# Order of the short products and the decay of the own block in the prefix of a hybrid trunk layer

### What does this kernel compute?

```python
def ssd_scan(x, dt, A, Bm, Cm):
    a = jnp.moveaxis(jnp.cumsum(dt * A.reshape(G, hpg), axis=2), 2, -1)
    dtx = x.astype(jnp.float32) * dt[..., None]
    decay_in = jnp.exp(jnp.where(causal, a[..., :, None] - a[..., None, :], -jnp.inf))
    cb = jnp.einsum('bctgn,bcsgn->bcgts', Cm, Bm)
    y_diag = jnp.einsum('bcghts,bcsghp->bctghp', cb[:, :, :, None] * decay_in, dtx)
    decay_out = jnp.moveaxis(jnp.exp(a[..., -1:] - a), -1, 2)
    states = jnp.einsum('bcsgn,bcsghp->bcghpn', Bm, dtx * decay_out[..., None])
    ...
    y_off = jnp.einsum('bctgn,bcghpn->bctghp', Cm, prev) * jnp.moveaxis(jnp.exp(a), -1, 2)[..., None]
    return (y_diag + y_off).reshape(b, L, H, P)

def ssd_mixer(z, xbc, dt_raw, ...):
    xbc = jax.nn.silu(causal_conv(xbc, conv_w) + conv_b)   # four taps
    xs, Bm, Cm = jnp.split(xbc, [SSM_D_INNER, SSM_D_INNER + gn], axis=-1)
    dt = jax.nn.softplus(dt_raw + dt_bias)
    A = -jnp.exp(a_log)
    y = ssd_scan(xs, dt, A, Bm, Cm) + d_skip[:, None] * xs
    ...

def reference(x, ...):
    h = rms_norm(x, norm_mix_g)
    q, k, v, z, xbc, dt_raw, g_att, g_ssm = jnp.split(h @ w_in, offsets, axis=-1)
    ...
```

### What does the change do?

The c tiles leave the alternation. Their weights go to the staging area, their results to banks of their own (three side by side in `sums`, one in `small`), three of them convolved as one batch on VectorE. The small products of the step sizes (`turn_dt`, `sum_steps`) are issued in the middle of a wide tile. The decay exponents of the own block are no longer products: one more small product gives the running sums of the steps as rows by head, these are stored to a scratch tensor in HBM, read back for each group spread over all 128 partitions, and GpSimd subtracts the running sum of the other position and takes the minimum with zero; ScalarE then takes one exponential for each group. `spread_steps`, `segments` and `segment_decays` are gone.

```diff
--- before.py
+++ after.py
...
 REL_BUCKETS = 32
-TILES = [("b", 0), ("b", 1), ("b", 2), ("c", 0), ("c", 1), ("b", 3), ("c", 2), ("c", 3)] + [("x", j) for j in range(X_TILES)]
-X_AT = 2 * GROUPS
-CONV_TILES = len(TILES)
-SPLIT = [n for n, (kind, _) in enumerate(TILES) if kind != "c"]
+TILES = [("b", g) for g in range(GROUPS)] + [("x", j) for j in range(X_TILES)] + [("c", g) for g in range(GROUPS)]
+X_AT = GROUPS
+WIDE = GROUPS + X_TILES
 WARM_UP = 28
-EVACUATE_NEXT = {2: 2, 5: 1}
 C_COLS = P + TAPS - 1
 HALO_COLS = 2 * P
-TURN_B = {2: (0, 1), 5: (2,), X_AT: (5,)}
...
-            for n in range(RAW, CONV_TILES):
-                if is_c(n - RAW):
-                    sp.wait_ge(product, n - RAW + 1)
-                else:
-                    sp.wait_ge(low, order(n - RAW) + 1)
+            for n in range(RAW, RAW + 2):
+                sp.wait_ge(low, n - RAW + 1)
+                load(n)
+            for g in range(GROUPS):
+                sp.wait_ge(a_low, KD - DEPTH + g + 1)
+                sp.wait_ge(squared, KD - DEPTH + g + 1)
+                at = (WIDE + g) * P
+                sp.dma_start(staging[:, g, :], a["w_xbc"][at:at + P, :]).then_inc(c_in[g], 16)
+            for n in range(RAW + 2, WIDE):
+                sp.wait_ge(low, n - RAW + 1)
                 load(n)
             sp.wait_ge(rest_used, 1)
             for c in range(stream.PLACES):
                 if c == stream.PLACES // 2:
-                    sp.wait_ge(product, CONV_TILES)
+                    sp.wait_ge(product, WIDE)
                 stream.load(sp, a["w_stream"], c)
...
+            pool.wait_ge(own_sum_kept, 1)
+            pool.dma_start(own_sum_dram, own_sum_rows).then_inc(own_sum_stored, 16)
+            pool.wait_ge(own_sum_stored, 16)
+            for g in range(GROUPS):
+                if g >= 2:
+                    pool.wait_ge(within_made, TILES_PER_GROUP * (g - 1))
+                    pool.wait_ge(decay_ready, g - 1)
+                part, heads = decay[:, g % 2, :, :], slice(HEADS_PER_GROUP * g, HEADS_PER_GROUP * (g + 1))
+                rows = bass.AP(own_sum_dram.tensor, HEADS_PER_GROUP * g * P, [[0, P], [P, HEADS_PER_GROUP], [1, P]])
+                pool.dma_start(part, rows).then_inc(own_sum_in, 16)
+                pool.wait_ge(own_sum_in, 16 * (g + 1))
+                link(pool.tensor_tensor(part, part, own_sum[:, heads].unsqueeze(2).to_broadcast([P, HEADS_PER_GROUP, P]),
+                                        ALU.subtract))
+                pool.tensor_scalar(part, part, 0.0, None, ALU.min).then_inc(spans_ready, 1)
         @block.tensor
         def _(pe):
             def multiply_block(n, k, w, h, start, stop):
                 for half in two:
-                    mm = pe.matmul(bank(n)[:, half * HALF:(half + 1) * HALF], w[:, order(n) % 2, k * P:(k + 1) * P],
+                    mm = pe.matmul(bank(n)[:, half * HALF:(half + 1) * HALF], w[:, n % 2, k * P:(k + 1) * P],
                                    h[:, k, half * HALF:(half + 1) * HALF], start=start, stop=stop)
                 return mm
...
+            def multiply(n, half_way=None):
                 pe.wait_ge(evacuated, n - 1)
-                if is_c(n):
-                    pe.wait_ge(raw_in[n % RAW], 16 * (n // RAW + 1))
+                pe.wait_ge(low, n + 1)
+                for k in range(KD):
+                    if k == KD // 2 and half_way is not None:
+                        half_way()
+                    multiply_input(n, k)
+            def c_out(g):
+                return flat(sums[:, :, :])[:, g * C_COLS:(g + 1) * C_COLS] if g < GROUPS - 1 else small[:, 0:C_COLS]
+            def multiply_c(g):
+                pe.wait_ge(c_in[g], 16)
+                if g == 0:
                     pe.wait_ge(halo_made, 1)
-                    for k in range(KD):
-                        mm = pe.matmul(bank(n)[:, 0:C_COLS], w_raw[:, n % RAW, k * P:(k + 1) * P],
-                                       halo_h[:, k, HALO_COLS - C_COLS:], start=(k == 0), stop=(k == KD - 1))
-                    mm.then_inc(product, 1)
-                    return
-                pe.wait_ge(low, order(n) + 1)
+                    pe.wait_ge(dt_rows_ready, 1)
+                if g == GROUPS - 1:
+                    pe.wait_ge(dt_asked, 1)
                 for k in range(KD):
-                    multiply_input(n, k)
+                    mm = pe.matmul(c_out(g), staging[:, g, k * P:(k + 1) * P], halo_h[:, k, HALO_COLS - C_COLS:],
+                                   start=(k == 0), stop=(k == KD - 1))
+                mm.then_inc(c_product, 1)
             def turn_tile(n):
                 pe.wait_ge(silued, n + 1)
                 if 0 < n <= X_AT:
-                    pe.wait_ge(b_kept, order(n))
+                    pe.wait_ge(b_kept, n)
                 elif n > X_AT:
                     pe.wait_ge(skipped, n - X_AT)
...
             def sum_steps():
                 pe.wait_ge(steps_ready, 1)
+                pe.wait_ge(c_evacuated, 2)
                 earlier = OWN * SSM_HEADS
                 pe.matmul(small[:, 0:earlier], const.later, flat(step[:, 0:OWN, :]), start=True, stop=False)
                 pe.matmul(small[:, 0:earlier], const.ones, flat(after[:]), start=False, stop=True)
-                pe.matmul(small[:, earlier:earlier + SSM_HEADS], const.upto, step[:, OWN, :],
+                pe.matmul(small[:, earlier:earlier + SSM_HEADS], const.upto, step[:, OWN, :], start=True, stop=True)
+                pe.matmul(small[0:SSM_HEADS, 2 * P:3 * P], step[:, OWN, :], const.upto,
                           start=True, stop=True).then_inc(steps_summed, 1)
             def multiply_cb():
-                pe.wait_ge(silued, X_AT)
+                pe.wait_ge(b_own_kept, GROUPS)
+                pe.wait_ge(c_silued, 2)
                 for g in range(GROUPS):
                     mm = pe.matmul(sums[:, g, :], b_own[:, g, :], c_own[:, g, :], start=True, stop=True)
                 mm.then_inc(cb_made, 1)
-            def segments(g, r):
-                n = 2 * g + r
-                pe.wait_ge(steps_spread, g + 1)
-                if n == 0:
-                    pe.wait_ge(decays_out, 1)
-                else:
-                    pe.wait_ge(segments_read, n)
-                if r == 0 and g >= 2:
-                    pe.wait_ge(off_added, g - 1)
-                pe.matmul(small[:, :], const.later, steps_in[:, 4 * r:4 * r + 4, :].rearrange("p a b -> p (a b)"),
-                          start=True, stop=True).then_inc(segments_made, 1)
             def sum_tile(j):
...
                 for c in range(OWN):
                     pe.matmul(sums[:, slot, :], b_nat[:, c, g, :], x_scaled[:, j % 2, c, :],
                                    start=(c == 0), stop=(c == OWN - 1))
-                pe.wait_ge(decay_ready, 2 * g + 2)
+                pe.wait_ge(decay_ready, g + 1)
                 for h in two:
                     mm = pe.matmul(sums[:, 2 + slot, 64 * h:64 * h + 64],
                                    decay[:, g % 2, 2 * (j % TILES_PER_GROUP) + h, :],
             def read_state(g):
                 pe.wait_ge(state_kept, TILES_PER_GROUP * (g + 1))
-                pe.wait_ge(segments_read, min(2 * g + 4, 2 * GROUPS))
+                if g == 0:
+                    pe.wait_ge(decays_out, 1)
+                else:
+                    pe.wait_ge(off_added, g)
                 pe.matmul(small[:, :], c_own[:, g, :], state[:, g % 2, :], start=True, stop=True).then_inc(off_made, 1)
...
             raise_clock()
             multiply_as_it_comes()
             multiply_dt()
-            for n in range(2, CONV_TILES + 3):
-                if n < CONV_TILES - 1:
+            multiply(2, half_way=turn_dt)
+            turn_tile(0)
+            for g in range(GROUPS - 1):
+                multiply_c(g)
+            multiply(3)
+            turn_tile(1)
+            multiply_c(GROUPS - 1)
+            turn_tile(2)
+            multiply(X_AT, half_way=sum_steps)
+            turn_tile(3)
+            multiply_cb()
+            for n in range(X_AT + 1, WIDE + 3):
+                if n < WIDE - 1:
                     multiply(n)
-                elif n == CONV_TILES - 1:
+                elif n == WIDE - 1:
                     multiply_last()
-                elif n == CONV_TILES:
+                elif n == WIDE:
                     keys_and_values(0)
-                elif n == CONV_TILES + 1:
+                elif n == WIDE + 1:
                     keys_and_values(1, range(KD // 2))
-                if n == 2:
-                    turn_dt()
-                for b in TURN_B.get(n, ()):
-                    turn_tile(b)
-                if X_AT <= n - 1 < CONV_TILES:
+                if n - 1 < WIDE:
                     turn_tile(n - 1)
-                if n == X_AT:
-                    sum_steps()
-                    multiply_cb()
-                if X_AT <= n - 2 < CONV_TILES:
+                if X_AT <= n - 2 < WIDE:
                     sum_tile(n - 2 - X_AT)
```

(192 more changed lines are left out.)

39 lines of the change are left out of this document (10 added, 29 removed).

### What did one profiled run look like?

One profiled execution on the slowest core, in us unless ns is written; L12 is line 12 of the kernel. 1 busy time (PEld: TensorE's weight loads), 2 busy tenths in 40 slices (PEclk: granted clock), 3 DMA queues, 4 the chain that ended last, 5 costly groups with the idle time before them and its releaser, 6 DMA issues. The chain is left out here.

```text
span 949.3 us, 10175 instructions; the slowest of 8 cores (935.2 to 949.3 us)
## 1 busy us (share of the span) xinstructions
PE 783.2 (83%) x3092; PEld 516.2 (54%) x3092; DVE 569.2 (60%) x1011; ACT 303.5 (32%) x507; POOL 176.2 (19%) x169
## 2 busy tenths in 40 slices
PE   8998999999999989889985569576877768666677
PEld 7677788888888746656864224232343324222225
DVE  6476576675765626658956555455656565575544
ACT  7234431322313135688621202121121212222323
POOL 0306000000000000000003132333343333333230
PEclk9989999999999999899988688889797988889899
DMA  8603201101100669955998899999999999999991
GB/s 247 181 5 108 71 23 45 45 23 45 35 11 1 182 215 299 308 221 209 320 342 273 312 321 330 341 340 338 335 331 331 334 337 328 333 329 320 339 331 45
DMA packets 30806, 210.81 MB, mean 222 GB/s; under 512 B 4416, under 2 KB 6032, under 8 KB 10912
## 3 DMA queue, kind: packets, MB, share of 16 engines
q0 software_dynamic: 19200, 135.93, 43.0%
q1 hardware_dynamic: 11408, 74.23, 23.8%
q10 hardware_dynamic: 144, 0.00, 0.0%
HBM read 209.59 MB, written 0.55 MB: 221 GB/s over the span
## 5 line engine op out<-in xcount | busy, mean ns | idle before, releaser
L1690 PE MATMUL peer_expert_acc<-peer_rows,peer_diagonal 128*128 128x512 f32 x508 | 264.0, 678 | 131.1 <-ACT peer_diagonal L1764 131.1
L1622 POOL DMA_INDIRECT peer_rows<-in_peer_uv,peer_expert x128 | 149.7, 1170 | 668.6 <-DVE peer_expert L1835 409.8
L1690 PEld LDWEIGHTS peer_expert_acc<-peer_rows,peer_diagonal 128*128 128x128 f32 x508 | 107.8, 219 | 279.9 <-issue 279.9
L1887 DVE SCALAR_TENSOR_TENSOR peer_rows<-peer_rows,peer_h 128x1024 f32<-128x1024 f32 x128 | 154.4, 1225 | 122.6 <-DMA peer_rows<-in_peer_uv,peer_expert 120.1
L349 PE MATMUL banks<-split_input,prefix_w_hi 128*128 128x512 f32 x320 | 90.2, 402 | 3.2 <-ACT split_input L583 1.4
L349 PE MATMUL prefix_odd_banks<-split_input,prefix_w_hi 128*128 128x512 f32 x320 | 91.5, 408 | 0.0
L1759 ACT ACTIVATE peer_hidden<-peer_hidden 128x4 f32<-128x4 f32 (+1 forms) x38 | 7.8, 206 | 236.5 <-DVE peer_rows L1887 236.4
L735 DVE SCALAR_TENSOR_TENSOR prefix_conv<-prefix_padded,prefix_taps,prefix_conv 128x1024 f32<-128x1024 f32 x60 | 77.1, 1285 | 6.4 <-DVE prefix_padded_c L715 0.4
L349 PEld LDWEIGHTS banks<-split_input,prefix_w_hi 128*128 128x128 f32 x320 | 59.7, 189 | 20.1 <-issue 6.5
L349 PEld LDWEIGHTS prefix_odd_banks<-split_input,prefix_w_hi 128*128 128x128 f32 x320 | 60.5, 190 | 17.7 <-issue 3.9
L349 PE MATMUL prefix_odd_banks<-split_input,prefix_w_lo 128*128 128x512 f32 x160 | 50.8, 398 | 0.0
(11 more groups left out here) (341 smaller groups left out, 1060.7 us busy)
## 6 DMA issues: line engine op xcount, KB each, us to landing
stream<-in_w_stream SPq DMA_DIRECT2D x25, 2048.0 KB, 12.3
prefix_w_raw<-in_w_xbc SPq DMA_DIRECT2D x24, 512.0 KB, 4.1
prefix_staging<-in_x_t SPq DMA_DIRECT2D x8, 512.0 KB, 6.2
peer_rows<-in_peer_uv,peer_expert POOLq DMA_INDIRECT x128, 11.1
halo_h<-in_x_t SPq DMA_DIRECT2D x1, 1024.0 KB, 8.8
bias<-scratch_rel_row POOLq DMA_DIRECT2D x1, 1024.0 KB, 7.7
experts_keys<-in_peer_keys SPq DMA_DIRECT2D x1, 1024.0 KB, 13.0
halo_h<-in_w_ple SPq DMA_DIRECT2D x1, 1024.0 KB, 10.1
```

The source lines that it names most:

```text
L1622: pool.indirect_dma_start(rows[:, r, :], None, a["peer_uv"], bass.IndirectOffsetOnAxis(ap=expert[:, slot:slot + 1], axis=0)).then_inc(gath ...
L1690: mm = pe.matmul(expert_acc[:, half, :], diagonal[:, slot % DIAGONALS, :], rows[:, slot % RING, D + half * HALF:D + (half + 1) * HALF], st ...
L1887: dve.scalar_tensor_tensor(out=u, in0=u, scalar=1.0, in1=h[:], op0=ALU.mult, op1=ALU.mult, accum_out=hidden[:, slot:slot + 1]).then_inc(do ...
```

### How fast was the old version?

| | |
|---|---|
| median of 3 runs | 974.0 us |
| lowest, highest | 948.3, 1007.08 us |
| the profiled execution's own time | 950.83 us |
| its span, slowest core (core 7) | 949.3 us |
| spans of the 8 cores | 935.2 to 949.3 us |
| TensorE, VectorE, ScalarE, GpSimd busy | 83%, 60%, 32%, 19% |
| prefix, 50 to 100 us: TensorE, VectorE busy | 45.62, 35.07 us of 50 |
| prefix, 150 to 200 us: TensorE, VectorE busy | 50.00, 32.98 us of 50 |
| granted TensorE clock, 60 to 65, 65 to 70, 70 to 75 us | 0.98, 0.50, 0.83 |
| granted TensorE clock, 100 to 350 us | 1.00 |

### What did the forecast say?

TensorE was taken to set the pace where the change acts; -9 us (head), -6 us (segment products) and +0.3 us (added product) were summed to -15 us of 950. Predicted 942 us, range 929 to 968 us.

### Faster or slower?

New time over old: 0.9841, so faster.

The changed kernel took 943.1 us in the median of 10 runs (932.29 to 990.36), the kernel before 958.34 us (947.76 to 1007.08, 10 runs). The ratio is 0.9841 with an interval of 0.9774 to 0.9908. The ratios and the tables by stage leave out the runs and cores in which a die ran at a lower clock throughout, which the medians contain. Run again on another chip, the ratio was 0.9854 (0.9829 to 0.9879).

A forecast was written before the change was run, and what follows sets the result against it.

The forecast's parts named there:

- TensorE paces the stage, and what is saved reaches the end: Third wide tile to prefix end, about 50 to 340 us: TensorE waits for almost nothing; savings reach the end.
- The segment products, 6 us: Eight products for the own block's decay, 8.6 us busy, some 7 us after overlap, one counted in the head: -6 us.
- The head, 9 us: Third wide tile to tenth tile, 57.7 us: nearly all 10 us of waits and half-clock stretch go, -9 us.
- the work that stays: In the head: three wide tiles, 33.8 us, plus about 14 us of c and small products, so 48 us.
- The spread lies beside the path: Store, spread, passes and exponential take 20 us, within the two wide tiles before the decay's first use.
- The GpSimd passes: Two GpSimd passes over 1,024 columns for the spread sums come to about 6 us.
- The strongest way to the other side: GpSimd's 6 us passes and late decays hold up VectorE by over 6 us in each of four groups: 962 us.
- The sum: Whole kernel: head -9, segment products -6, one added small product +0.3, together -15 us of 950, or 1.6%.
- The bad case: Whole kernel ends at 962 us if VectorE is held up by over 6 us in each of four groups.

### Why was the prediction right, and where its sum was off?

Main cause of the measured outcome: TensorE paces the prefix, and the change took about 13 us out of its order there, 6.3 us of products and 7 us of waits and half clock between short products. Everything behind the prefix takes as long as it did, within 1 us in two traces on one chip.

- **TensorE paces the stage, and what is saved reaches the end.** Right. With eight TensorE products of the removed shape, which nobody reads, added to the changed kernel, the x stage went from 209.09 to 215.45 us, all that the change had won there. Against that, VectorE's tap passes took 3.5 us more after the change, and no wait of TensorE came of it.
- **The segment products, 6 us.** Right: 6.34 us for the seven in the x stage, in all eight cores of the three traces of the kernels before and after. Putting the products back and keeping the new order gave 0.9915 of the time before; the new decay alone gave about 0.990. The whole change is at 0.984.
- **The head, 9 us.** The mechanism was right, the size was too large: 57.35 us before, 50.61 and 50.34 after, so 6.7 to 7.0 us. The term of the sum that was mis-sized is the work that stays, taken as 48 us. It took 50.3 on most cores, of which 1.6 us is a wait that the forecast had counted as gone: TensorE waits for ScalarE to copy a turned b tile, and ScalarE stands behind the SiLU of the three batched c tiles. That wait hangs on the place of the small product that turns the step sizes: issued 5.6 us later, behind its wide tile, it grew to 4.5 us, the clock fell behind it, and the head took 55.0 us.
- **What the head's gain is made of.** Before, five waits of 5.5 us in all, after, one of 1.6; the rest is mostly the clock. In the trace before, six of eight cores fell to a granted clock of 0.50, the lower of the two levels, within 62 to 74 us, and the one core that never fell had a head of 54.76 us against a mean of 57.35. With the kernel before and its two short waits filled by products that nobody reads, seven cores held the full clock and the head took 55.40 us. So some 2 to 2.6 us are clock and some 4 to 5 us waits and one product. This split was not forecast in numbers. The Trainium skill, "TensorE: Matmul & The Clock Gate", Part 1, says that the throttled state is the default and that activity releases it; the filled waits agree.
- **The spread lies beside the path.** Right: forecast 20 us from the sums to the exponential, measured 22.3 (94.96 to 117.23 us), 3 of them ScalarE's delay in taking the exponential up, and TensorE never waited for it. The GpSimd passes were forecast at 6 us and took 6.3. The strongest way to the other side, VectorE held up by them, happened and stayed harmless: three tap passes took 5.51 instead of 4.06 us. The weighed decay was ready 1.9 us ahead of its use, which reflects the places that ScalarE's and VectorE's programs give to the exponential and the weighing and not the length of the spread: with the new decay alone, in the old order, the sums came some 11 us later, and it was still ready 1.7 to 3.9 us ahead. What a margin of zero would have cost wasn't tried.
- **The sum.** Forecast -15 us of 950, or 1.6%, and 942 us; measured 943.1 us and ratios of 0.984 and 0.985, so 14 to 15 us. The share came out well, in part by luck: the head's term was 2 us too large, and the 1 to 2 us that no stage explains made up for it. That 942 lies within 1.1 us of the measured time is luck as well: 950 less 15 is 935, and 942 takes a time before of 957 us that the forecast doesn't name (958.34 was measured). The bad case was added up loosely as well: 6 us in each of four groups on top of 942 is 966, not 962. Head and x stage carry 13.1 of it in the first trace after the change and 13.4 in the second; the remaining 1 to 2 us could not be placed in any stage, and are within what mix and expert stages differ by from one trace to the next.

### What carries over to other kernels?

Where TensorE paces a stage, read its timeline and not its busy time: short products that lie between long ones cost their waits for other engines and sometimes the clock behind them, and the cure is to issue them inside a long product or back to back in banks of their own. A small product that starts a long chain on other engines belongs as early as its inputs allow, since a wait far behind it can grow with each microsecond by which the chain starts later (2.9 us here). Work that can be expressed as a sum of two vectors may leave TensorE for a transfer and an idle engine, if the first use lies far enough behind: here 22 us of chain and 1 us of weighing had 33 us of room.

### What did the runs show that was not expected?

- Two waits of 0.3 and 1.2 us around small products were enough: on 11 of 16 cores, in two kernels with the same waits, the granted clock fell to 0.50 there, for 6.8 us on nine of them, 3.4 us on one and 10.2 us on one. Whether it fell differed from core to core in one run. Filling the two waits kept it on seven cores of eight and shortened the kernel by 0.4%.
- GpSimd's pass with one tensor and one constant was its slower one: 3.55 us for the minimum over 128x1024, 1.89 to 2.75 us for the subtraction with two inputs.
- At full clock the x stage repeats to 0.1 us over cores, chips and kernels with the same products in it, while the means of the mix and expert stages differ by 2 to 7 us between traces. A difference of 6 us in a whole time of 950 us was thus far easier to see in one stage of one trace than in ten timed runs.
